# Placing small buffers between the large ones in the scratchpad of a two-layer mixer kernel

### Which function is being tuned?

```python
p = h @ w_in[l]                  # 512 x 2048 by 2048 x IN_COLS, layer 1
y = concatenate([y_lru, y_ml, y_mo], axis=-1)
x = x + y @ w_out[l]
x = x + memory_cross_attention(hx, hm, xa_wq[l], xa_wkv[l], xa_wo[l])
...                              # layer 2: the same pattern, D_IN columns,
...                              # four branches, 4 * D_MODEL gate columns, w_out_2
```

### What was edited?

No instruction, size or wait is changed; the order in which tiles are given their offsets is. Four small tiles, `par` (264 floats, 1,056 bytes, rounded up to 1,088), `count16` (64 bytes), `small` (192 bytes) and `gate_bias` (rounded up to 64 bytes), stood at the end and now stand between large ones.

```diff
         w_hi = keep("w_hi", [P, RING, HALF], F32R)
         w_lo = keep("w_lo", [P, RING, HALF], F32R)
-
+        par = keep("par", [P, NPARAM])
         ht_hi_at, ht_lo_at = take(KT * T * 4), take(KT * T * 4)
         ht_hi = at("ht_hi", [P, KT, T], ht_hi_at, F32R)
         ht_lo = at("ht_lo", [P, KT, T], ht_lo_at, F32R)
+        count16 = keep("count16", [P, 16])
         m_at = take(M_REGION)
         m_end = m_at + M_REGION
         raw = keep("raw", [P, RING, HALF])
+        small = keep("small", [P, 48])
         xy_at = take(KT * T * 4)
         xy = at("xy", [P, KT, T], xy_at)
+        gate_bias = keep("gate_bias", [4, 2])
         kv1_at = take(8192)
...
         dist = keep("dist", [P, T])
         ident_at = place[0]
         ident = keep("ident", [P, P])
         ones = keep("ones", [P, P])
-        par = keep("par", [P, NPARAM])
-        small = keep("small", [P, 48])
-        count16 = keep("count16", [P, 16])
-        gate_bias = keep("gate_bias", [4, 2])
```

### Where does the old version spend its time?

The page is one execution under the profiler, slowest core; times in us unless marked ns, Lnnn a source line. Parts: engine busy times, 40 slices in busy tenths (PEclk is TensorE's granted clock), DMA queues, the critical chain, the costliest instruction groups (busy, mean ns, idle before and its releaser), DMA issues.

```text
span 3201.1 us, 41942 instructions
## 1 busy us (share of the span) xinstructions
PE 3186.8 (100%) x15426; PEld 2665.0 (83%) x15426; DVE 1341.0 (42%) x1885; ACT 1290.4 (40%) x1992; POOL 1063.6 (33%) x460
## 2 busy tenths in 40 slices
PE   9999999999999999999999999999999999999999
PEld 8877888888888888888888888888888888888887
DVE  3573321113123534401111111144369999999802
ACT  6543322333235534332323324422335555555532
POOL 7633333333443434443433433344430000000043
PEclk9999999999999999999999999999999999999999
DMA  8622323233433423243333333433444444444442
GB/s 291 179 79 67 86 66 86 79 85 98 120 107 100 144 74 93 80 134 102 86 86 92 87 84 92 133 104 92 150 133 134 140 137 138 134 134 134 143 153 99
DMA packets 546540, 364.49 MB, mean 114 GB/s; under 512 B 18809, under 2 KB 505209, under 8 KB 545145
## 3 DMA queue, kind: packets, MB, share of 16 engines
q1 hardware_dynamic: 522912, 321.50, 35.3%
q10 hardware_dynamic: 23512, 41.40, 3.7%
HBM read 333.49 MB, written 29.36 MB: 113 GB/s over the span
## 4 chain that ended last, share of the span: by engine, by line
PE 97%; DVE 1%; ACT 1%; POOL 0%; issue 0%; DMA 0%; DVEq 0%; ACTq 0%; POOLq 0%
PE proj L785 59%; PE s L1556 10%; PE t L1556 8%; PE s L1600 3%; PE proj L1556 1%; PE s L1255 1%; PE proj L1600 1%; PE t L1600 1%; PE t L810 1%; PE s L854 1%; PE s L847 1%; PE t L1255 1%; PE proj L1255 1%; PE s L1080 1%; PE s L1061 1%; PE s L948 1%
## 5 line engine op out<-in xcount | busy, mean ns | idle before, releaser
L756 POOL TENSOR_TENSOR w_lo<-raw,w_hi 128x1024 fp32r<-128x1024 f32 x431 | 1061.5, 2477 | 2111.6 <-ACT w_hi L1637 2084.7
L785 PE MATMUL proj<-ht_hi,w_hi 128*128 128x512 f32 x2400 | 956.0, 398 | 0.0
L785 PE MATMUL proj<-ht_hi,w_lo 128*128 128x512 f32 x2400 | 935.6, 390 | 0.0
L785 PE MATMUL proj<-ht_lo,w_hi 128*128 128x512 f32 x2400 | 934.8, 389 | 0.0
L1637 ACT ACTIVATE w_hi<-raw 128x1024 fp32r<-128x1024 f32 x396 | 404.3, 1053 | 386.3 <-PE proj L785 223.9
L785 PEld LDWEIGHTS proj<-ht_lo,w_hi 128*128 128x128 f32 x2400 | 451.2, 188 | 95.1 <-issue 4.8
L785 PEld LDWEIGHTS proj<-ht_hi,w_lo 128*128 128x128 f32 x2400 | 450.6, 188 | 95.8
L785 PEld LDWEIGHTS proj<-ht_hi,w_hi 128*128 128x128 f32 x2400 | 451.0, 188 | 94.7 <-issue 4.8
L3593 DVE TENSOR_TENSOR w_lo<-raw,w_hi 128x1024 fp32r<-128x1024 f32 x128 | 156.1, 1219 | 16.0 <-ACT w_hi L2507 14.9
L2511 ACT ACTIVATE w_hi<-t_w 128x1024 fp32r<-128x1024 f32 x96 | 101.9, 1061 | 106.1 <-DVE t_w L3611 53.3
L3593 DVE TENSOR_TENSOR w_lo<-t_w,w_hi 128x1024 fp32r<-128x1024 f32 x96 | 116.9, 1217 | 12.8 <-ACT w_hi L2511 12.8
(11 more groups left out here) (693 smaller groups left out, 4948.7 us busy)
## 6 DMA issues: line engine op xcount, KB each, us to landing
raw<-in_w_in_dram SPq DMA_DIRECT2D x404, 512.0 KB, 3.8
raw<-in_w_out_dram SPq DMA_DIRECT2D x64, 512.0 KB, 3.9
g_zt<-z_spill SPq DMA_DIRECT2D x64, 256.0 KB, 3.9
raw<-in_xa_wkv_dram SPq DMA_DIRECT2D x16, 512.0 KB, 7.2
raw<-in_w_mem_kv_dram SPq DMA_DIRECT2D x16, 512.0 KB, 3.8
raw<-in_w_br_gla_dram SPq DMA_DIRECT2D x16, 512.0 KB, 4.0
z_spill<-z_early ACTq DMA_DIRECT2D x32, 256.0 KB, 3.1
raw<-in_w_br_pool_dram SPq DMA_DIRECT2D x16, 512.0 KB, 4.2
```

Source lines behind the costliest of these rows:

```text
L756: pool.tensor_tensor(w_lo[:, slot, :], raw[:, slot, :], w_hi[:, slot, :].bitcast(F32), ALU.subtract).then_inc(lo_done, 1)
L785: ins = pe.matmul(dst, w, x[:, kt, c0:c1], start=first and n == 0 and m == 0, stop=last and n == len(kts) - 1 and m == 2)
```

### How fast was the old version?

| | |
|---|---|
| time, median of three runs | 3202.45 us |
| the profiled execution: span | 3201.1 us |
| PE (TensorE matmul) busy | 3186.8 us, 100% of the span |
| PEld (weight load, overlaps PE) | 2665.0 us, 83% |
| DVE (VectorE) | 1341.0 us, 42% |
| ACT (ScalarE) | 1290.4 us, 40% |
| POOL (GpSimd) | 1063.6 us, 33% |
| chain of waits that ended last | PE 97%; DVE 1%; ACT 1% |
| granted TensorE clock in 40 slices | 9 tenths or more in all |

### What did the forecast say?

The prediction took TensorE's matmul pace to bound the kernel and summed 3202.4 + 16.0 (`ht` to +64) - 2.5 (`yp` leaving -64) = 3216 us, range 3194 to 3230, with chance 0.48 of slower by over 0.2%.

### Faster or slower?

Slower: a run takes 0.7% more time than it did.

The changed kernel takes 3224.58 us (3224.01 to 3226.48, three runs) where the kernel before took 3202.45: 22.1 us more, a ratio of 1.007 with a 95% interval of 1.0056 to 1.0085. The profiled executions differ by 23.2 us (spans of 3224.3 and 3201.1 us). The granted clock is 0.999 of full speed, so TensorE ran at 2.4 GHz in both.

What follows compares the result with a forecast made beforehand.

Steps and rivals of the forecast that it cites:

- TensorE sets the time, so placement counts only through the pace of matmuls.: Whole kernel: TensorE busy 3186.8 of 3201.1 us, 97% of the chain its own; other engines and transfers have slack.
- The offset against the weights, and not the stretch, explains: Matmul pace follows the moving tile's offset from the weights: 226.7 ns at 0, about 229 at +64, 233.3 at -64.
- `ht` takes the 228.9 ns of +64 with it: Projections: 7,200 matmuls with moving `ht` cost 2.2 ns more each, 16.0 us in all.
- The reading that 228.9 ns is one matmul of 560 cycles in every three: Matmuls at +64: about 549 cycles each, which one of 560 cycles in every three gives.
- `yp`, leaving -64, gives back 2.5 us.: The 384 `yp` matmuls leave the worst offset, 233.3 ns, and at 226.7 ns give back 2.5 us.
- The offsets +128 and +320 were put at no change: Matmuls of `yh`, `s1`, `s2` and `s4`: their new offsets appear in no row, so they were priced at no change.
- Only the projections with moving `ht` were priced.: For `ht`, the sum held only the 7,200 projection matmuls, three groups of 2,400, at 16.0 us more.
- The rival on the other side: `ht` matmuls: +64 halves a weight-load collision, 48 us less, about 3152 us; chance of faster by over 0.2%: 0.23.

### Why was the prediction right, and which of its terms were missing?

The main cause of the 22.1 us: the pace of a matmul depends on where its moving tile lies against its stationary tile modulo 512 bytes, and the change moved the activations `ht_hi` and `ht_lo` from offset 0 to +64 of the weights. With these two tiles alone put back, and everything else left as the change has it, the kernel took 3206.5 us against 3224.6, so 18.1 of the 22.1 us are theirs. With all tiles and the weights shifted together, `ht` at the same address as in the changed kernel, it took 3202.5 us, as before. With `ht` alone put at -64 it took 3243.6 us.

- *TensorE sets the time, so placement counts only through the pace of matmuls.* Right. Its busy time grew from 3186.8 to 3209.3 us and the chain stayed 97% its own. GpSimd's slower `w_lo` step (2477 to 2523 ns) lay in slack: it stayed slow, at 2513 ns, when `ht` was put back and the time fell.
- *The offset against the weights, and not the stretch, explains why `yp` (the moving tiles of one second-layer projection) ran at 233.3 ns and `o` (those of the cross attention's output) at about 229.* Right. Moved from -64 to +256, `yp` ran at 226.7 ns in the same stretch, and `ht` put at -64 ran at 233.3. `o`, moved from +64 to +192, went from 229.6 to 233.5 ns, and `ht` put at +64 ran at 228.9; `o` at 0 was not run.
- *`ht` takes the 228.9 ns of +64 with it, 16.0 us over its 7,200 projection matmuls.* Right in mechanism and pace: a stretch of 792 took 181.29 us, 228.9 ns each. Summed over all 7,200 it was 13.6 us: the 6,393 that ran at 226.7 ns before lost 16.3 us, and the other 807 gave back 2.7. The reading that 228.9 ns is one matmul of 560 cycles in every three, the others at 544, did not hold: in that stretch most distances were 226 ns behind `ht_hi` by `w_hi`, 229 behind `ht_lo` by `w_hi` and 232 behind `ht_hi` by `w_lo`.
- *`yp`, leaving -64, gives back 2.5 us.* It gave back 2.54 us.
- *The offsets +128 and +320 were put at no change for want of a row.* This is one of the two steps that failed. `yh` and `yl`, the mixers' outputs, moved from 0 to +128, went from 226.7 to 232.4 ns in a stretch of 288, 4.3 us in all, and the wide (512-column) products of `s1` and `s2`, sums for the second layer's gates, lost 2.0 us. `s4`, a third such sum, moved from -64 to +320, gave back 0.7 us in its wide products (233.0 to 230.3 ns) and lost 0.6 in its narrow ones, so no change was right for it in sum. That it stood at -64, which the forecast had priced as the worst offset for `yp`, went unused.
- *Only the projections with moving `ht` were priced.* This is the other step that failed. In 1,152 matmuls `ht` is the stationary tile and the weights move. There the offset is -64 as seen from the stationary tile, and the pace went from 226.7 to 233.3 ns: 7.5 us that the sum did not have. The narrow gate products of `ht`, 256 columns wide, became faster and gave back 3.8 us, also unpriced.

The forecast sum was 16.0 - 2.5 = 13.5 us more and the measurement 22.1, 8.6 us above it. The missing terms, 7.5 + 4.3 + 2.0 - 3.8 = 10.0 us, less the 2.4 us that the `ht` term was too large, make up 7.6 of these. The direction and the main term were earned; that 3224.6 us still lies within the forecast 3194 to 3230 is owed to the width of that range, since nothing in the sum stood for the missing terms.

The rival on the other side, that the 32 cycles above 512 at offset 0 are a collision that +64 would halve, found nothing for it: no 512-column stretch read here ran below 226.7 ns at any offset.

What stays open is which two reads get in each other's way, if it is reads. With `w_lo` put at +64 from `w_hi` and `ht` (some tiles of smaller weight moved as well), the kernel took 3233.1 us, 30.5 us more, and the longest distance did not stand behind the matmul that has the load of `w_lo` beside it but one matmul later, behind the one that uses `w_lo`. The other distances grew too, though less, so neither the load beside a matmul nor its own weights alone explain it. Whether the recorded order hides a shift of one, or a delay carries over from one matmul into the next, was not tried. That another engine's or a transfer's traffic is the cause of what `ht` lost does not fit: with `ht` alone put back, the stage buffer, the transfers and GpSimd's slower step stayed as the change has them, and `ht` ran at 226.7 ns.

The Trainium skill, page "TensorE: Matmul & The Clock Gate", section "Step-by-step: what each phase is for", says that loading the next tile's weights does not steal SBUF read bandwidth from the running matmul. This case's traces show that the sentence cannot be read as though the place of the weights did not matter to the running matmul: with the same instructions, 792 matmuls took 179.54 to 184.81 us by the place of the tiles alone, and 183.04 with `ht` still at 0 from `w_hi` and `w_lo` moved. The measurement decides; whether bandwidth is what is lost, no run here shows.

### What carries over to other kernels?

In a kernel that TensorE bounds, read the pace of matmuls for each pair of moving and stationary tile, and set it beside their offset modulo 512 bytes: here a shift by 64 bytes was worth 1% (+64) to 3% (-64) of each 512-column matmul. Price every role of a tile that moves, also that of the stationary operand, and do not put an offset that no row shows at no change. A shift that takes the weights along is the control that tells the relation from the address.

### What did the runs show of the hardware?

The pace of 512-column matmuls by the offset of the moving tile from the stationary one, at full granted clock:

| offset | tile | ns, from |
|---|---|---|
| 0 | `ht`, `yh` | 226.7 (179.54 us for 792, 65.28 us for 288) |
| +64 | `ht` | 228.9 (181.29 us for 792) |
| +128 | `yh` | 232.4 (66.92 us for 288) |
| +192 | `o` | 233.5 (11.21 us for 48) |
| +256 | `yp` | 226.7 (2.04 us for 9, 87.06 us for 384) |
| +320 | `s4`, among the other gate products | 230.3 (58.96 us for 256) |
| -64 | `ht`; weights over stationary `ht` | 233.3 (184.81 us for 792, 44.79 us for 192) |

At 2.4 GHz 226.7 ns are 544 cycles and 233.3 ns are 560. The table counts modulo 512 bytes, the length of one row of a 128-column weight tile, but its rows fit a period of 256 as well: +256 ran as 0 did (226.7 ns), +192 as -64 did (233.5 and 233.3), and +320 near +64 (230.3 and 228.9). No run was made to tell the two apart.

A pace is a mean. In the stretch of 792 with `ht` at -64, nearly all distances alternated between about 231 and 236 ns, whichever pair of tiles ran; at 0 nearly all were 226 or 227.

Not expected: matmuls of 256 columns with moving `ht` go the other way. They took 119 ns each at offset 0 (122.09 us for 1,024), 115.5 at +64 and 113.7 at -64. Those of `s1` and `s2` hardly changed from 0 to +128 (119.5 and 119.4 ns). The recorded duration of one weight load stayed at 188 ns in both traces, so the row of the load does not show what the pace loses. And GpSimd's subtraction of `w_hi` from `raw` took 2477 ns with `raw` at -64 from `w_hi`, and 2523 or 2513 ns with it at +64.
